# Half of a modulation product computed with its weights as the stationary operand, between the matmuls of a gated linear attention

### What is the reference?

```python
m  = jnp.split((jax.nn.silu(c) @ mod_w[l] + mod_b[l])[:, None, :], N_MOD, axis=-1)
mc = jnp.split((jax.nn.silu(c_ctx) @ mod_w[l] + mod_b[l])[None, None, :], N_MOD, axis=-1)
...
n = modulate(rms_norm(h), m[3], m[4])
nc = modulate(rms_norm(hc), mc[3], mc[4])
...
out, _, _ = token_mixers(n, s_fw, s_bw, hyena_kernels(n_lat, *filt_w), *mix_w)   # hgrn2 attention and hyena
h = h + m[5] * out
h = half_ffn(h, m[6], m[7], m[8], ffn_w_gate[l, 1], ffn_w_up[l, 1], ffn_w_down[l, 1])
```

### Which lines change?

The 128x128 blocks of the weights become the stationary operand and the two SiLU vectors the moving one, so that each matmul gives 128 outputs in their final layout, in 2 columns, summed over the 8 blocks of 128 inputs. All units have places of their own in PSUM bank 7. `modv` is computed from there at the end. The row copies, the folds, the copies of the folds, the padding of `silc` to 32 columns and the waits between units go. `mean(3)` on VectorE now stands ahead of the additions into `modv`.

```diff
-        silc, rows = sb("silc", [P, DT, 32]), sb("mod_rows", [P, T])
-        raw = sb("mod_raw", [P, 2 * UNITS, 2])
+        silc = sb("silc", [P, DT, 2])
+        raw = ps[:, 7, T:T + 4 * UNITS].rearrange("p (m s) -> p m s", s=2)
...
+            mean(3)
             modv, first = S["modv"], 4 * MOD_FIRST
-            dve.wait_ge(fold_out, UNITS)
+            dve.wait_ge(ring.used, C_MOD_REST + UNITS // 2)
...
-            mean(3)
             normalise(3)
...
-                if x:
-                    take_fold(2 * x - 2)
                 if x % 2 == 0 and x >= 2:
                     squares(x // 2 - 1)
-                if x:
-                    take_rows(2 * x - 1)
-                    take_fold(2 * x - 1)
-                take_rows(2 * x)
-            take_fold(UNITS - 2)
-            take_rows(UNITS - 1)
-            take_fold(UNITS - 1)
             squares(3)
             root(3)
...
-            def mod_rows(u):
+            def mod_columns(u):
                 n, half = C_MOD_REST + u // 2, u % 2
-                if u:
-                    pe.wait_ge(fold_out, u)
-                else:
+                if u == 0:
                     pe.wait_ge(silc_ready, 1)
                 if half == 0:
                     ring.arrived(pe, n)
                 w = ring.view(n, DT, CH)
-                for k in range(DT):
-                    g = k % 4
-                    ins = pe.matmul(ps[32 * g:32 * g + 32, 7, T:2 * T], silc[:, k, :], w[:, k, half * T:(half + 1) * T],
-                                    start=(k < 4), stop=(k >= 4))
-                ins.then_inc(ring.used if half else rows_made, 1)
-
-            def fold_rows(u):
-                pe.wait_ge(rows_out, u + 1)
                 for m in range(2):
-                    ins = pe.matmul(ps[:, 7, T + 2 * m:T + 2 * m + 2], rows[:, m * P:(m + 1) * P], S["fold"][:],
-                                    start=True, stop=True)
-                ins.then_inc(folded, 1)
+                    at, c = T + 4 * u + 2 * m, half * T + m * P
+                    for k in range(DT):
+                        ins = pe.matmul(ps[:, 7, at:at + 2], w[:, k, c:c + P], silc[:, k, :], start=(k == 0),
+                                        stop=(k == DT - 1))
+                if half:
+                    ins.then_inc(ring.used, 1)
 
             pe.wait_ge(masks_in, 16)
             for x in range(8):
-                if x:
-                    fold_rows(2 * x - 1)
                 state_part(x)
-                mod_rows(2 * x)
+                mod_columns(2 * x)
                 score_part(x)
-                fold_rows(2 * x)
                 if x % 2 == 0 and x >= 2:
                     norm_part(x // 2 - 1)
                 out_part(x)
-                mod_rows(2 * x + 1)
-            fold_rows(UNITS - 1)
+                mod_columns(2 * x + 1)
             norm_part(3)
```

More of the change, by code:

```diff
@@ L773, in hgrn2 @@
          q_decay, kd_turned, kdt_ready, s0_made, s0_out, scores, prod_ready, cross_done, o_done, sq_ready,
-         summed, mean_ready, root_ready, head_done, act_step, dve_step, silc_zero, silc_ready, rows_made, rows_out,
-         folded, fold_out) = semaphores(
+         summed, mean_ready, root_ready, head_done, act_step, dve_step, silc_ready) = semaphores(
             ctx, nc, " ".join(f"hg_{s}" for s in """masks_in diff_ready
@@ L778, in hgrn2 @@
             cross_done o_done sq_ready summed mean_ready root_ready head_done act_step dve_step
-            silc_zero silc_ready rows_made rows_out folded fold_out""".split()))
+            silc_ready""".split()))
         block = ctx.enter_context(nc.Block())
@@ L786, in _ @@
             refill(sp, ring, chunks, C_MOD_REST, MOD_CHUNKS - MOD_FIRST)
-        @block.gpsimd
-        def _(pool):
-            pool.memset(silc[:], 0.0).then_inc(silc_zero, 1)
         @block.vector
@@ L889, in root @@
                 act.activation(rs, rs, ACT.Sqrt).then_inc(root_ready, 1)
-            def take_rows(u):
-                if u % 2:
-                    act.wait_ge(ring.used, C_MOD_REST + u // 2 + 1)
-                else:
[L895 to L904, removed]
+            act.activation(silc[:], VA[:, VA_C:VA_C + 2 * DT].rearrange("p (s k) -> p k s", s=2),
                            ACT.Silu).then_inc(silc_ready, 1)
```

### What did one profiled run look like?

The page is one execution under the profiler, slowest core; times in us unless marked ns, Lnnn a source line. Parts: engine busy times, 40 slices in busy tenths (PEclk is TensorE's granted clock), DMA queues, the critical chain, the costliest instruction groups (busy, mean ns, idle before and its releaser), DMA issues. The chain is left out here.

```text
span 2799.9 us, 30844 instructions
## 1 busy us (share of the span) xinstructions
PE 2408.3 (86%) x12945; PEld 1646.3 (59%) x12945; DVE 1072.1 (38%) x2297; ACT 613.3 (22%) x1040; POOL 2.2 (0%) x8
## 2 busy tenths in 40 slices
PE   5889999799785989959786998999699678999896
PEld 2378888589672789938673433433288643433342
DVE  2142345457663255624854211111137633211112
ACT  1242234445320055601211111100112111011110
POOL 0000000000000000000000000000000000000000
PEclk9999999999897999979898999999899898999998
DMA  9512232235332245253006899999730048999995
GB/s 327 201 60 91 84 120 83 80 122 187 139 121 75 90 151 173 84 170 113 9 8 269 340 431 431 430 431 430 255 129 1 16 177 338 430 431 430 430 430 245
DMA packets 131287, 599.27 MB, mean 214 GB/s; under 512 B 11708, under 2 KB 24326, under 8 KB 105734
## 3 DMA queue, kind: packets, MB, share of 16 engines
q1 hardware_dynamic: 129990, 591.96, 53.4%
q10 hardware_dynamic: 1152, 5.24, 0.5%
HBM read 594.03 MB, written 3.15 MB: 213 GB/s over the span
## 5 line engine op out<-in xcount | busy, mean ns | idle before, releaser
L138 DVE TENSOR_TENSOR n_w_low<-weights,n_w_high 128x512 fp32r<-128x512 f32 (+1 forms) x376 | 250.3, 668 | 340.3 <-ACT n_w_high L132 340.1
L151 PE MATMUL ps<-n_NH,n_w_high 128*128 128x256 f32 (+1 forms) x1056 | 345.1, 327 | 16.3 <-DVE n_w_low L138 16.1
L151 PE MATMUL ps<-n_NL,n_w_high 128*128 128x256 f32 (+1 forms) x1056 | 344.1, 326 | 0.0
L151 PE MATMUL ps<-n_NH,n_w_low 128*128 128x256 f32 (+1 forms) x1056 | 343.9, 326 | 0.0
L132 ACT ACTIVATE n_w_high<-weights 128x512 fp32r<-128x512 f32 (+1 forms) x376 | 229.3, 614 | 387.8 <-PE ps L151 386.4
L2632 PE MATMUL ps<-more,XT 128*64 128x512 f32 x1120 | 295.9, 594 | 10.6 <-DMA weights<-in_moe_w_up 6.5
L2632 PE MATMUL ps<-weights,XT 128*64 128x512 f32 x928 | 257.1, 602 | 7.9 <-DMA weights<-in_moe_w_up 7.9
L151 PEld LDWEIGHTS ps<-n_NH,n_w_high 128*128 128x128 f32 x1056 | 201.9, 191 | 34.8 <-DVE n_NL L432 16.6
L151 PEld LDWEIGHTS ps<-n_NH,n_w_low 128*128 128x128 f32 x1056 | 201.9, 191 | 16.5
L151 PEld LDWEIGHTS ps<-n_NL,n_w_high 128*128 128x128 f32 x1056 | 202.0, 191 | 16.3
L2632 PEld LDWEIGHTS ps<-more,XT 128*64 128x64 f32 x1120 | 93.1, 137 | 170.7 <-issue 170.2
(11 more groups left out here) (543 smaller groups left out, 3352.5 us busy)
## 6 DMA issues: line engine op xcount, KB each, us to landing
more<-in_moe_w_up SPq DMA_DIRECT2D x38, 2048.0 KB, 31.7
more<-in_moe_w_down SPq DMA_DIRECT2D x38, 2048.0 KB, 28.4
weights<-in_moe_w_gate SPq DMA_DIRECT2D x32, 2048.0 KB, 29.2
more<-in_moe_w_gate SPq DMA_DIRECT2D x32, 2048.0 KB, 30.9
weights<-in_moe_w_up SPq DMA_DIRECT2D x26, 2048.0 KB, 29.5
weights<-in_moe_w_down SPq DMA_DIRECT2D x26, 2048.0 KB, 29.0
weights<-in_w_in SPq DMA_DIRECT2D x20, 2048.0 KB, 8.1
weights<-in_mod_w SPq DMA_DIRECT2D x18, 2048.0 KB, 9.1
```

The source lines that it names most:

```text
L138: dve.tensor_tensor(low, self.source(q), high.bitcast(F32), ALU.subtract).then_inc(self.low_ready, 1)
L151: ins = pe.matmul(out, a, b, start=(first and i == 0), stop=(last and i == 2))
```

### What were the times without the change?

| what | value |
|---|---|
| median of three runs | 2806.51 us |
| profiled execution, its time / its span | 2801.64 us / 2799.9 us |
| TensorE matmuls busy over the span | 2408.3 us (86%) |
| VectorE / ScalarE busy over the span | 1072.1 us (38%) / 613.3 us (22%) |
| attention stage in the span | about 712 to 847 us |
| first and last modulation matmul in it | 719.5 and 839.3 us |
| TensorE busy in 735 to 751 us | 14.98 of 16.00 us, granted clock 1.00 |
| VectorE busy in 735 to 751 us | 12.87 of 16.00 us |
| ScalarE busy in 735 to 751 us | 4.58 of 16.00 us |

### Faster or slower?

New time over old: 1.0215, so slower.

The changed kernel takes 2864.95 us (median of four runs, 2864.2 to 2875.18) against 2807.66 us before (median of four runs, where the three recorded ahead of the prediction gave 2806.51): a ratio of 1.0215, 95% interval 1.0187 to 1.0243, so 2.2% slower. The forecast was slower too, but by 19 us and not by 57 us (difference of the medians).

What follows compares the result with a forecast made beforehand. TensorE's order was taken to bound the attention stage: 59 us added against 33.3 us removed, about 26 us, then 26 - 3 - 1 - 3 = +19 us, none hidden later, giving 2826 us, range 2812 to 2842 us.

Steps and rivals of the forecast that it cites:

- That TensorE sets the pace, and that the copies' removal is worth little: Attention stage: TensorE's own order sets the pace; removing ScalarE's copies is worth no more than the folds' 4.0 us wait.
- 512 instructions at 0.115 us, as dear as wide ones because each loads 128x128 weights: Attention stage, TensorE: 16 units of 16 two-instruction matmuls add 59 us; having only 2 moving columns does not help.
- That filling the gaps would keep the clock up, worth 3 us back: Attention stage: granted clock falls after thin stretches; with the gap filled some falls should go, worth some 3 us.
- The shorter wait of the state products, 3 us: Attention stage: the state product's 7.8 us wait for VectorE's copy shrinks by about 3 us.
- the shorter end of the stage, 1 us: End of attention stage: the last unit no longer has two copies and a fold behind it, about 1 us.
- The sum without the clock: Attention stage: about 26 us of added TensorE time, less 3 us of wait and 1 us at the end.
- The bound on the slow side: Attention stage: if the stream of 2-column matmuls lets the clock fall, some 2840 us; no separate chance given.

### Why the prediction missed

**The main cause.** TensorE's granted clock fell from 0.93 to 0.71 over the attention stage although the engine was almost always busy, because the new products have a moving operand of 2 columns. With nothing changed but that operand padded by zeros to 128 columns, the clock was 0.98 and the kernel took 2817.44 us in place of 2864.95 us. With the operand at 32 columns, and so with the same zeroing and wait, it took 2860.29 us at a clock of 0.73. So 47.5 of 57 us (by the medians; 46 of 60 us by the ratios to the kernel before) are the clock's. The rest is the exchange of instructions, less what a clock fuller than before gives back. The matmul groups of the traces give the same 47 us:

| TensorE, us busy | before | after | after, 128 columns |
|---|---|---|---|
| row products and folds, or column products | 20.4 + 8.9 | 84.0 | 61.1 |
| score products (two groups) | 29.5 + 7.9 | 43.7 + 11.3 | 27.6 + 6.2 |
| output products | 30.2 | 30.2 | 30.2 |
| state products | 7.2 | 9.3 | 6.2 |
| length of the stage, us | 127.5 | 191.3 | 144.0 |
| granted clock in it | 0.93 | 0.71 | 0.98 |

Column products 22.9, score products 21.2 and state products 3.1 make 47.2 us, and the stages differ by 47.3. Half of this loss is thus on instructions that the change does not touch.

**That TensorE sets the pace, and that the copies' removal is worth little: right.** The stage grew with its busy time. ScalarE, freed of 32 small copies, waited longer and gained nothing for the kernel. Slower was the right direction, and not by luck: with the clock kept up the kernel is still 0.5% slower than before (ratio 1.0051).

**512 instructions at 0.115 us, as dear as wide ones because each loads 128x128 weights: right at full clock, wrong for the run.** At full clock they took 61.1/512 = 0.119 us. They took 84.0/512 = 0.164 us on average, since part of them ran at half clock, where a unit of 32 took 6.83 us in place of 3.86. The 22.9 us of extra time are worth 7.7 of the 16 units at that price, an estimate from these figures. The term of 59 us was 25 us short.

**That filling the gaps would keep the clock up, worth 3 us back: this is the step that failed.** It read the low clock of the kernel before as the price of pauses alone. In the kernel after there were few pauses, and the clock sank: busy 152.74 of 160 us in the inner stage, clock 0.71. Where 3 us were credited, 47 us were lost against the same kernel with the padded operand. The padded kernel shows what the idea was worth where the products are wide: the clock rose from 0.93 to 0.98, and the score products fell from 37.4 to 33.8 us.

**The shorter wait of the state products, 3 us, and the shorter end of the stage, 1 us: right.** The wait went from 7.8 to 4.1 us, in the padded kernel too. From the end of the last modulation matmul to the last reciprocal on VectorE 3.3 us passed before (839.68 to 842.98) and 1.5 us after (900.80 to 902.29).

**The sum without the clock: close.** The forecast of +19 us was for a stage near full clock; padded, the stage grew by 16.5 us. Wait and busy time agree with that: TensorE's matmuls rose from 108.8 to 133.5 us, and its idle time in the stage fell from 18.7 to 10.5 us.

**The bound on the slow side.** That a stream of 2-column matmuls might let the clock fall was named as a rival, but priced at some 2840 us, and left out of the likely case. No row stood behind that price. The clock's loss was 47 us: half of it on the column products, half on the score and state products that follow them.

No run shows why the granted clock follows the width of the moving operand; they show only that the wide operand keeps it up with the instructions, their order and their weights the same (the zeroing and the wait for it are in the 32-column kernel too). No width between 32 and 128 was run.

### What carries over to other kernels?

Before turning a product round so that the big matrix is stationary, count two things: its instructions, which here cost 0.12 us each at full clock whether 2 or 128 columns follow the weight load, and what the narrow moving operand does to the clock of everything around it. A busy TensorE is no evidence of full clock: read the granted clock beside the busy time, and look at untouched instructions, whose durations are the cheapest thermometer. If a narrow product must stay, padding it with zeros to 128 columns is a change of a few lines, worth 47 us here; 32 columns brought almost nothing (2860.29 us). Even padded, the turned product is no gain here: 2817.44 us against 2801.38 us for the row form on the same chip. Spreading narrow products among wide ones was the worst of all arrangements (2929.15 us).

### What did the runs show of the hardware that was not expected?

- More work ran faster: 128 columns took 61.1 us where 2 columns took 84.0 and 32 columns 84.4, for the same 512 instructions with the same weights.
- Narrow products, which take no less time than wide ones at full clock, slow down with the clock as well: equal units of 32 took 3.86 us at or near granted clock 1.00 and 6.83 us at 0.50. The Trainium skill, "TensorE: Matmul & The Clock Gate", section "LDWEIGHTS (loading the stationary operand)", gives the columns over 1.2 in ns, from which an estimate for 128 columns is 107 ns. The spacing of these instructions in the trace is above it at both levels: 0.121 us at full clock, 0.213 us at the low one.
- Mixing narrow and wide one by one held the clock at 0.51 for 258 us, while with the narrow ones in units of their own (32 instructions, then the wide ones) it averaged 0.71.
